# Filling two TensorE gaps in the layer norms, and moving two centrings to Pool

### What is the reference?

```python
def layer_norm(x, g, b):
    xf = x.astype(jnp.float32)
    mu = xf.mean(-1, keepdims=True)
    var = jnp.square(xf - mu).mean(-1, keepdims=True)
    return ((xf - mu) * lax.rsqrt(var + LN_EPS) * g.astype(jnp.float32) + b.astype(jnp.float32)).astype(x.dtype)
...
for l in range(DEPTH):
    qa, ka, va, qb, kb, vb, lf, ga, gb = project_in(xp, w_in[l], b_f[l])
    ...
    y = merge_out(oa, ob, ga, gb, w_pa[l], w_pb[l], w_o[l])
    xp = layer_norm(ALPHA * xp + y, ln1_g[l], ln1_b[l])
    f, cst = conv_ffn(xp, ..., w_gate[l], w_up[l], conv_w[l], conv_b[l], w_down[l])
    xp = layer_norm(ALPHA * xp + f, ln2_g[l], ln2_b[l])
```

### What does the change do?

TensorE multiplies a spent tile (`r_rounded`, by the constant `mean_r`) into a bank whose contents have been read, five times after it has spread the mean and six times after it has spread the reciprocal deviation; nothing reads the result. Pool centres tiles 1 and 2 as soon as the mean is spread. VectorE, which centred all tiles, centres the other six, and makes the low part of tile 0 ahead of scaling tile 2. The semaphore counts follow.

```diff
+        pool_centred = sem("pool_centred")
+        POOL_CENTRES = (1, 2)
...
+                def centre_some(i):
+                    pool.wait_ge(mean_copied, n(l, i + 1, 2))
+                    for o in POOL_CENTRES:
+                        nc.gpsimd.tensor_tensor(gates[:, o, :], gates[:, o, :], mean_q,
+                                                ALU.subtract).then_inc(pool_centred, 1)
...
+                centre_some(0)
+
                 passed(tails_turned, n(l, 1, 1))
...
                 pool.sem_inc(rows_free, 1)
+                if l < DEPTH - 1:
+                    centre_some(1)
...
                     spread_out(part_mean).then_inc(mean_spread, 1)
+                    keep_warm(i, 5)
...
+            def keep_warm(i, count):
+
+
+                out = bank[TILE[("wo" if i == 0 else "down", KC - 1)] % 4]
+                for _ in range(count):
+                    pe.matmul(out[:, 0:TOK], mean_r[:], r_rounded[:], start=True, stop=True)
+
             def spread_rstd(l, i):
 
                 pe.wait_ge(mean_copied, n(l, i + 1, 2))
                 pe.wait_ge(rstd_ready, n(l, i + 1, 2))
                 spread_out(part_rstd).then_inc(rstd_spread, 1)
+                keep_warm(i, 6)
...
+                    by_vector = [o for o in range(KC) if o not in POOL_CENTRES]
+
                     def centre(o):
                         ve.tensor_tensor(gates[:, o, :], gates[:, o, :], mean_q, ALU.subtract).then_inc(centred, 1)
+
+                    def wait_centred(o):
+                        if o in POOL_CENTRES:
+                            dve.wait_ge(pool_centred, n(l, len(POOL_CENTRES) * i + POOL_CENTRES.index(o) + 1,
+                                                        2 * len(POOL_CENTRES)))
+                        else:
+                            dve.wait_ge(centred, n(l, len(by_vector) * i + by_vector.index(o) + 1, 2 * len(by_vector)))
...
                     def scale(o):
-                        dve.wait_ge(centred, n(l, KC * i + o + 1, 2 * KC))
+                        wait_centred(o)
...
-                        centre(1)
                         scale(1)
-                        centre(2)
-                        for o in range(KC):
+                        lo(0)
+                        scale(2)
+                        centre(3)
+                        for o in range(1, KC):
                             lo(o)
                             if o + 2 < KC:
                                 scale(o + 2)
...
-                    dve.wait_ge(centred, n(l, KC + n_done + 1, 2 * KC))
+                    dve.wait_ge(centred, (2 * DEPTH - 1) * (KC - len(POOL_CENTRES)) + n_done + 1)
```

### What did one profiled run look like?

One profiled execution on the slowest core, in us unless ns is written; L12 is line 12 of the kernel. 1 busy time (PEld: TensorE's weight loads), 2 busy tenths in 40 slices (PEclk: granted clock), 3 DMA queues, 4 the chain that ended last, 5 costly groups with the idle time before them and its releaser, 6 DMA issues.

```text
span 919.9 us, 16777 instructions
## 1 busy us (share of the span) xinstructions
PE 897.7 (98%) x6396; PEld 873.3 (95%) x6396; DVE 600.8 (65%) x1285; ACT 498.6 (54%) x935; POOL 151.3 (16%) x247
## 2 busy tenths in 40 slices
PE   8999999998999999999899999999989999999996
PEld 8889999998999999999899999999989999999996
DVE  5876654888756666546578755558878666665554
ACT  5956544546755555533388565544476555554331
POOL 1325693000000000000010385900000000001000
PEclk9999999998999999999999999999999999999998
DMA  8665587542555455445434465864516544546421
GB/s 253 198 195 155 175 93 209 175 147 69 168 156 158 138 152 148 147 152 155 147 114 153 133 203 165 108 211 141 158 54 196 156 145 140 159 148 211 156 84 58
DMA packets 48560, 139.89 MB, mean 152 GB/s; under 512 B 7909, under 2 KB 14017, under 8 KB 48481
## 3 DMA queue, kind: packets, MB, share of 16 engines
q1 hardware_dynamic: 39088, 124.43, 45.0%
q0 software_dynamic: 8144, 13.41, 6.6%
q10 hardware_dynamic: 1248, 0.98, 0.4%
HBM read 132.67 MB, written 6.24 MB: 151 GB/s over the span
## 4 chain that ended last, share of the span: by engine, by line
PE 93%; DVE 2%; issue 0%; ACT 0%; DVEq 0%; ACTq 0%
PE bank L723 28%; PE bank L724 27%; PE bank L725 27%; PE spares L1011 2%; PE spares L809 2%; PE bank L769 1%; PE bank L765 1%; PE bank L766 1%; PE spares L983 1%; PE spares L980 1%; PE spares L969 1%; DVE raw L1604 0%; DVE raw L1596 0%; DVE roped_b L1533 0%; PE bank L864 0%
## 5 line engine op out<-in xcount | busy, mean ns | idle before, releaser
L723 PE MATMUL bank<-act_hi,w_hi 128*128 128x320 f32 x1280 | 399.1, 312 | 1.4 <-DVE w_lo L1297 1.4
L724 PE MATMUL bank<-act_lo,w_hi 128*128 128x320 f32 x1280 | 395.6, 309 | 0.2 <-issue 0.2
L725 PE MATMUL bank<-act_hi,w_lo 128*128 128x320 f32 x1280 | 395.5, 309 | 0.0
L1297 DVE TENSOR_TENSOR w_lo<-raw,w_hi 128x1024 fp32r<-128x1024 f32 (+1 forms) x233 | 282.5, 1214 | 105.8 <-ACT w_hi L1056 105.1
L1056 ACT CAST w_hi<-raw 128x1024 fp32r<-128x1024 f32 (+1 forms) x233 | 240.2, 1032 | 153.2 <-PE bank L725 147.2
L723 PEld LDWEIGHTS bank<-act_hi,w_hi 128*128 128x128 f32 x1280 | 240.2, 188 | 8.8 <-issue 4.5
L724 PEld LDWEIGHTS bank<-act_lo,w_hi 128*128 128x128 f32 x1280 | 240.3, 188 | 0.5 <-issue 0.5
L725 PEld LDWEIGHTS bank<-act_hi,w_lo 128*128 128x128 f32 x1280 | 240.3, 188 | 0.0
L723 PE MATMUL bank<-h_hi,w_hi 128*128 128x320 f32 x352 | 108.9, 309 | 0.0
L725 PE MATMUL bank<-h_hi,w_lo 128*128 128x320 f32 x352 | 108.8, 309 | 0.0
L724 PE MATMUL bank<-h_lo,w_hi 128*128 128x320 f32 x352 | 108.8, 309 | 0.0
(11 more groups left out here) (216 smaller groups left out, 1099.1 us busy)
## 6 DMA issues: line engine op xcount, KB each, us to landing
raw<-in_units SPq DMA_DIRECT2D x201, 512.0 KB, 3.8
raw<-in_units SPq DMA_DIRECT2D x32, 448.0 KB, 3.3
bias<-f_rows POOLq DMA_DIRECT2D x16, 192.0 KB, 3.1
kv<-v_rows POOLq DMA_DIRECT2D x10, 128.0 KB, 2.6
raw<-in_units SPq DMA_DIRECT2D x6, 192.0 KB, 7.6
out<-kv POOLq DMA_DIRECT2D x2, 512.0 KB
out<-raw SPq DMA_DIRECT2D x4, 256.0 KB, 2.2
xT<-in_x_t SPq DMA_DIRECT2D x6, 160.0 KB, 7.3
```

Of the source, the lines that this page charges most:

```text
L723: pe.matmul(out, wh, hi[:, k0 + c, :], start=begin and c == 0, stop=False)
L724: pe.matmul(out, wh, lo[:, k0 + c, :], start=False, stop=False)
L725: mm = pe.matmul(out, wl, hi[:, k0 + c, :], start=False, stop=end and c == n_chunks - 1)
L1297: ve.tensor_tensor(w_lo[:, slot, :, :].rearrange("p c e -> p (c e)")[:, 0:w], raw[:, slot, 0:w], hi.bitcast(F32), ALU.subtract).then_inc(l ...
```

### What were the times without the change?

| | |
|---|---|
| time, median of 3 runs | 921.32 us (920.96 to 924.36) |
| time of the profiled execution | 921.94 us |
| its span | 919.9 us |
| TensorE busy (PE) | 897.7 us, 98% |
| VectorE busy (DVE) | 600.8 us, 65% |
| ScalarE busy (ACT) | 498.6 us, 54% |
| Pool busy | 151.3 us, 16% |
| mean granted TensorE clock | 0.99 of full speed |
| share of the chain that ended last | TensorE 93%, VectorE 2% |

### What was predicted before the run?

TensorE was taken to bound the kernel, busy nearly the whole span. Losses of 2.9, 2.1 and 1.7 us in three norms make 6.7 us, of which 6 were taken as regained: 915.3 us, range 913.5 to 918.3.

### Faster or slower?

Run time went down by 0.7%.

| | before | after |
|---|---|---|
| time, median of 5 runs | 921.69 us (920.96 to 924.36) | 915.3 us (915.0 to 917.7) |
| ratio | | 0.993, 95% interval 0.991 to 0.995 |
| time of the profiled execution | 921.94 us | 915.64 us |
| its span | 919.9 us | 913.9 us |
| TensorE busy | 897.7 us, 98% | 897.1 us, 98% |

The kernel is 6.4 us faster, 0.7%. TensorE issues 33 products more (6,429 in place of 6,396: eleven in each of three norms) and is busy for about as long as before.

The account below looks back on a forecast made before the run.

Parts of the forecast that it names:

- The main cause: In three norms, after TensorE's waits of 1.0 and 1.2 us, the clock falls to 0.50; spent products keep it up.
- The size: In the three norms' groups, 2.9, 2.1 and 1.7 us, 6.7 in all, are lost to clock and a short wait; 6 return.
- the rival: Clock falls anyway, later in the group; Pool slows VectorE on the chain, 0.5 us per norm: 923 us; no separate chance given.
- both gaps' products: Five products (0.73 us) fit the 1.0 us gap, six (0.88 us) the 1.2 us gap, delaying nothing on the chain.
- a tile every 1.32 us: In the groups, VectorE and ScalarE must supply at this pace; one every 1.20 us before, so they just keep up.
- tile 0's low part come about 0.9 us earlier: In each norm's group, the first tile's low part was claimed to come about 0.9 us earlier.

### Why was the prediction right?

**The main cause, that idle gaps in the norms cost TensorE its clock and the spent products keep it: right.** Before, the granted clock fell to 0.50 (1.2 GHz) behind the two waits of 1.0 and 1.2 us in each of the three norms, and a part of the following group ran at half pace. In the second norm tile 0's six products on its high part still ran at the full pace; there the clock fell about 1 us into the group, as a third wait began, 0.5 us for tile 0's low part. With the eleven products per norm put into the kernel before, and nothing else, the clock stayed at 1.00 (2.4 GHz) and the time went from 921.46 to 916.86 us. With everything else of the change and no such products, the clock fell to 0.50 to 0.55 and the time was 921.63 us. The products do no useful work and the rest was left as it was, so the time came back through the clock. The Trainium skill ("TensorE: Matmul & The Clock Gate", section "What's actually happening") says that the throttled state is the default and that activity releases it; these runs agree, with 0.50 without and 1.00 with the products.

**The size, 6.7 us lost in the groups, of which 6 would come back: right in the sum, by terms that partly cancel.** The groups shrank by 6.6 us, from 12.7, 11.9 and 11.5 us to 9.9 us each, which is the 9.8 us computed from the full-clock pace plus 0.1. (That pace, 0.147 us a product, is what the timeline shows; the quotient written for it, (0.60 - 0.31) / 2, is 0.145.) But the sum held no price for Pool slowing VectorE, which stood only in the rival. That term was missing: VectorE's first centring, alone 0.43 us, took 1.00 to 1.02 us beside Pool's, and every group began about 0.37 us later, 1.1 us in all. In the first norm the length from first sum to the unit behind the group fell from 18.34 to 15.84 us; over the three norms the profile shows 52.75 - 47.28 = 5.5 us saved, and the spans differ by 6.0 us. Most of the other 0.5 us lies between the second group's end and the third norm's first sum, 194.97 us before and 194.49 us after. The profiles of the four experiments have 194.50 to 194.62 us there, whether their clock fell in the norms or not: the one profile of the kernel before is long there, and nothing shows that the change saves it. The medians differ by 6.4 us, and their interval (0.991 to 0.995, or 4.6 to 8.3 us) takes in the 5.5 us. That the median met the forecast to a tenth is therefore partly luck.

**That both gaps' products fit and delay nothing: right.** After them TensorE still waited, 0.5 us, for the first tile, and with the products alone the first norm's group began 4.85 us after the first sum, as before. Whether both are needed, the forecast did not say. With only the first gap filled, in a kernel with Pool's centring, the remaining wait was 1.5 us, the clock fell in all three norms, and the time was 920.56 us, not measurably less than before.

**That VectorE and ScalarE would keep up with a tile every 1.32 us: right for the pace, but the first tiles needed Pool's help.** Wherever the clock stayed up, the groups ran at 1.32 us a tile from the third tile on, without Pool's part too; what came late was the low part of the first one or two. The forecast had tile 0's low part come about 0.9 us earlier and did not ask what it owed to Pool. In the first norm it began 5.39 us after the first sum in place of 5.94, 0.55 us earlier, the rest being VectorE's slow first centring. With the products and the early low part, but all centring on VectorE, the norms summed to 48.55 us and the time was 916.77 us; with the products alone they summed to 48.55 us too (916.86 us). Reordering alone only moved the wait: with the products alone the low part of tile 0 came 0.68 us behind the pace; with the new order it was 0.27 us at tile 0 and 0.30 us at tile 1, and the groups took 10.7 us either way. Taking two centrings off VectorE shortened each group by 0.8 us (10.7 to 9.9 us) for a start 0.37 us later: 0.43 us net per norm, 48.55 - 47.28 = 1.3 us in all. This comes from the profiles; the ratios of the times, 0.993 (0.991 to 0.995) and 0.9942 (0.992 to 0.9965), are not far enough apart to show it. Whether it pays while the clock falls is open: Pool's centring and the new order without the products gave a ratio of 0.999 (0.9965 to 1.0014), too wide for 1.3 us. Whether Pool's centring would do as well without the early low part was not tried.

**The rival, a clock that falls all the same and Pool slowing VectorE:** its second half happened, at 0.37 us a norm against the 0.5 us assumed, and was more than paid for; its first half did not: the clock read 1.00 in all three groups. Both together had been put at 923 us.

### What carries over to other kernels?

Where a bounding TensorE waits a microsecond or two on a chain of small steps, look at the granted clock behind the wait: the half-clock stretch that follows can cost more than the waits, here up to 2.9 us in a group behind waits of 1.0 and 1.2 us. Products of spent data into a free bank, sized to end before the awaited operand comes, delayed nothing here and took that loss away. Fill every gap of the chain or test that fewer will do: with only the first of two gaps filled, and Pool's centring in place, nothing was gained. With TensorE at full pace the next wait shows, here for the low parts of the first tiles (0.8 us a group). Reordering VectorE's work only moved it; taking two centrings off VectorE removed it, for 1.3 us net by the profiles, though VectorE's own first centring became slower beside Pool.

### What did the runs show of the hardware?

Pool's work slows VectorE in some operations and not in others. VectorE's centring reads two operands from the on-chip memory SBUF: 0.43 us alone for the first of a norm (0.48 to 0.49 us for later ones), 1.00 to 1.02 us while Pool centred another tile, in every run that had Pool's work. In each norm of the changed kernel it began about 0.2 us behind Pool's first tile, which took 0.86 us, and ended 0.35 us after that tile's end; Pool's second tile took 1.12 us. That would fit a VectorE that stands still until Pool's first tile is done, but no run tests it. Its scaling, which reads one operand from SBUF and one from PSUM (the memory that TensorE's products land in), began while Pool was in its second centring (218.06 us, Pool busy until 216.74 + 1.95 = 218.69 us) and took 0.49 us as before. The Trainium skill ("GPSIMD Engine Reference", section "1. Specifications") names this contention for VectorE instructions with two SBUF inputs; the trace agrees and gives the size, more than twice the time.

The clock fell behind waits that look small: 1.0 and 1.2 us in the kernel before. With the first gap filled, in a kernel with Pool's centring, five full-width products and the spreading of the reciprocal stood before a single wait of 1.5 us, and the clock read 0.50 behind it in each of the three norms; with the second gap filled as well, a wait of 0.5 us was left and it stayed at 1.00.
